# Output norm and out-projection of a hybrid decoder block taken three heads at a time, with the norm ahead of the FFN applied through a diagonal matrix and the end taken by halves

## The edit

It has eight parts. Line numbers in what stands "now" are those of the changed kernel.

1. `y` in two groups of three heads: each group has its own mean squares, power and semaphore step (`s_y6` counts to 2). The two multiplications by the norm of q go: `qeps` carries q's square sum into the epsilon, and sqrt(HD) goes into `zg`.
2. The second split of POOL waits for `s_y6` 2.
3. PE transposes and projects the first group while the second is made. The 8 `keep_clock` matmuls go. `y_tr` of the pooling part, with its copy on ACT, moves ahead of `v_new(LAST - 1)`.
4. Norm of the FFN: ACT squares by halves, and in place of scaling h and transposing it, DVE scales the identity (`rdiag`) and PE multiplies h by that diagonal.
5. `gate_up`: all h2n_hi products of a half first, then the h2n_lo products. Block 0 waits for `h2n_hi` first, and for `h2n_lo` only ahead of the latter.
6. The last `down` does one half of the output columns, then the other.
7. The end by halves: squares, gain, and at the last ACT scales and stores one half while DVE and SP do the other.
8. `keys(LAST)`, whose product is not used, goes.

```diff
# SyncE
-            sy.wait_ge(s_y6, 1)
+            sy.wait_ge(s_y6, 2)
             for h in range(3, GS):
                 g_load(h)
# GpSimd
                 if h == 0:
-                    pool.wait_ge(s_oms, 1)
-                    g.tensor_tensor(oc[:, 2, :], oc[:, 1, :], mhalf[:, 0:HEADS],
-                                    ALU.pow).then_inc(s_ort, 1)
+                    for gr in range(2):
+                        r = slice(G3 * gr, G3 * gr + G3)
+                        pool.wait_ge(s_oms, gr + 1)
+                        g.tensor_tensor(oc[:, 1, r], oc[:, 0, r], mhalf[:, r],
+                                        ALU.pow).then_inc(s_ort, 1)
+                    pool.wait_ge(s_y6, 2)
# ScalarE
-            act.wait_ge(s_h2, 2)
-            a.activation(junk[:, :], xo[:, :], ACT.Square,
-                         accum_out=hstat[:, 0:1]).then_inc(s_h2sq, 1)
+            for b in range(2):
+                r = slice(b * HALF, (b + 1) * HALF)
+                act.wait_ge(s_h2, b + 1)
+                a.activation(junk[:, r], xo[:, r], ACT.Square,
+                             accum_out=hstat[:, b:b + 1]).then_inc(s_h2sq, 1)
+            act.wait_ge(s_fh, 4)
+            act.wait_ge(s_h2rt, 2)
+            ch.link(a.activation(fin[:, HALF:], fin[:, HALF:], ACT.Copy, scale=fstat[:, 3:4]))
+            act.dma_start(out[:, HALF:], fin[:, HALF:]).then_inc(s_out, 16)
# VectorE
-                    if lv == 2:
+                    if lv == 2 and c0 + 1 < LAST:
                         keys(c0 + 1)
-            dve.wait_ge(s_osq, 2)
-            ch.link(v.tensor_tensor(oc[:, 0, :], sso[:, :], rq2[:, :], ALU.mult))
-            v.tensor_scalar(oc[:, 1, :], oc[:, 0, :], EPS * HD, None, ALU.add).then_inc(s_oms, 1)
-            dve.wait_ge(s_ort, 1)
-            ch.link(v.tensor_tensor(oc[:, 3, :], oc[:, 2, :], rq, ALU.mult))
-            for h in range(HEADS):
-                last = v.scalar_tensor_tensor(out=y[:, PT + h, :], in0=om[:, h, :],
-                                              scalar=oc[:, 3, h:h + 1], in1=zg[:, h, :], ...)
-            last.then_inc(s_y6, 1)
+            for gr in range(2):
+                dve.wait_ge(s_osq, gr + 1)
+                v.tensor_tensor(oc[:, 0, r], sso[:, r], qeps[:, r], ALU.add).then_inc(s_oms, 1)
+            for gr in range(2):
+                dve.wait_ge(s_ort, gr + 1)
+                for h in range(G3 * gr, G3 * gr + G3):
+                    last = v.scalar_tensor_tensor(out=y[:, PT + h, :], in0=om[:, h, :],
+                                                  scalar=oc[:, 1, h:h + 1], in1=zg[:, h, :], ...)
+                last.then_inc(s_y6, 1)
-            for b in range(2):
-                v.tensor_scalar(n2[:, r], xo[:, r], hstat[:, 2:3], None, ALU.mult)
+            v.tensor_scalar(rdiag[:, :], ident[:, :], hstat[:, 3:4], None,
+                            ALU.mult).then_inc(s_hn2, 1)
-            dve.wait_ge(s_down, NF)
+            dve.wait_ge(s_xo, 16 * 2)
             for b in range(2):
+                dve.wait_ge(s_down, NF + b)
                 ch.link(v.tensor_tensor(fin[:, r], ps[:, 6 + b, :], gate_f[:, r], ALU.mult))
                 v.tensor_tensor(xo[:, r], fin[:, r], xo[:, r], ALU.add).then_inc(s_fh, 1)
+                dve.wait_ge(s_fh, 2 * b + 1)
+                v.tensor_tensor(fin[:, r], xo[:, r], fgain[:, r], ALU.mult).then_inc(s_fh, 1)
# TensorE
-            keep_clock(0, 8)
             pe.wait_ge(s_y6, 1)
-            for b in range(2):
-                y_tr(b, PT + G3 * b, G3)
-            for b in range(2):
-                out_project(b, range(PT, KT)).then_inc(s_mix, 1)
+            y_tr(0, PT, G3)
+            out_project(0, range(PT, PT + G3))
+            pe.wait_ge(s_y6, 2)
+            y_tr(1, PT + G3, G3)
+            out_project(1, range(PT, PT + G3))
+            for b in range(2):
+                out_project(b, range(PT + G3, KT)).then_inc(s_mix, 1)
-                    last = t_.transpose(ps[:, b, n * P:(n + 1) * P], hn2[:, 4 * b + n, :],
-                                        ident[:, :])
+                    last = t_.matmul(ps[:, b, n * P:(n + 1) * P], xo[:, k * P:(k + 1) * P],
+                                     rdiag[:, :], start=True, stop=True)
+                    if j == 0:
+                        pe.wait_ge(s_h2hi, half + 1)
+                    for i, (n, w) in enumerate(parts):
+                        t_.matmul(ps[:, 2 + j % 3, :], h2n_hi[:, half * KH + n, :], ...)
                     if j == 0:
                         pe.wait_ge(s_h2lo, half + 1)
+                    for n in range(KH):
+                        last = t_.matmul(ps[:, 2 + j % 3, :], h2n_lo[:, half * KH + n, :], ...)
```

More of the change, by code:

```diff
@@ L985, in _ @@
             v_new(LAST - 1)
-            for gr in range(2):
-                act.wait_ge(s_o1, gr + 1)
-                a.activation(flat(om, gr), grp(5 + 2 * gr), ACT.Copy).then_inc(s_o1c, 1)
-            v_new(LAST)
             def y_copy(b, first, n_tiles):
@@ L998, in _ @@
             y_copy(0, 0, PT)
+            for gr in range(2):
+                act.wait_ge(s_o1, gr + 1)
+                a.activation(flat(om, gr), grp(5 + 2 * gr), ACT.Copy).then_inc(s_o1c, 1)
+            v_new(LAST)
             for gr in range(2):
@@ L1976, in _, with y_tr @@
                         (k_state, v_new, state_delta)[lv % 3](c0 - 2 + lv // 3)
+            def y_tr(b, first, n_tiles):
+                for n in range(n_tiles):
+                    last = t_.transpose(ps[:, b, n * P:(n + 1) * P], y[:, first + n, :], ident[:, :])
+                last.then_inc(s_ytr, 1)
             k_state(LAST - 1)
+            pe.wait_ge(s_ypool, 1)
+            pe.wait_ge(s_uf, LAST)
+            y_tr(0, 0, PT)
             v_new(LAST - 1)
@@ L1992, in _ @@
                       lambda h: Rm[:, h, :]).then_inc(s_o2, 1)
-            def y_tr(b, first, n_tiles):
-                for n in range(n_tiles):
-                    last = t_.transpose(ps[:, b, n * P:(n + 1) * P], y[:, first + n, :], ident[:, :])
-                last.then_inc(s_ytr, 1)
             def out_project(b, ks):
@@ L2036, in gate_up @@
                         pe.wait_ge(s_glo, g - G_POOL + 1)
+                    parts = [(n, w) for n in range(KH) for w in (g_lo, g_hi)]
+                    if j == 0:
+                        pe.wait_ge(s_h2hi, half + 1)
+                    for i, (n, w) in enumerate(parts):
+                        t_.matmul(ps[:, 2 + j % 3, :], h2n_hi[:, half * KH + n, :],
+                                  w[g % GS][:, n, :], start=(half == 0 and i == 0), stop=False)
                     if j == 0:
@@ L2039, in gate_up @@
                     for n in range(KH):
-                        k = half * KH + n
-                        for i, (h, w) in enumerate(((h2n_hi, g_lo), (h2n_lo, g_hi),
-                                                    (h2n_hi, g_hi))):
-                            last = t_.matmul(ps[:, 2 + j % 3, :], h[:, k, :], w[g % GS][:, n, :],
-                                             start=(k == 0 and i == 0),
-                                             stop=(k == KT - 1 and i == 2))
+                        last = t_.matmul(ps[:, 2 + j % 3, :], h2n_lo[:, half * KH + n, :],
+                                         g_hi[g % GS][:, n, :], start=False,
+                                         stop=(half == 1 and n == KH - 1))
                     last.then_inc(s_gh, 1)
@@ L2059, in down @@
                 pe.wait_ge(s_alo, j + 1)
-                for n in range(FK):
-                    for i, (h, w) in enumerate(((a_hi, d_lo), (a_lo, d_hi), (a_hi, d_hi))):
-                        for b in range(2):
-                            last = t_.matmul(ps[:, 6 + b, :], h[j % 2][:, n, :],
-                                             w[j % DS][:, n, b * HALF:(b + 1) * HALF],
-                                             start=(j == 0 and n == 0 and i == 0),
-                                             stop=(j == NF - 1 and n == FK - 1 and i == 2))
+                steps = [(n, i) for n in range(FK) for i in range(3)]
+                order = ([(b, n, i) for b in range(2) for n, i in steps] if j == NF - 1
+                         else [(b, n, i) for n, i in steps for b in range(2)])
+                for b, n, i in order:
+                    h, w = ((a_hi, d_lo), (a_lo, d_hi), (a_hi, d_hi))[i]
+                    last = t_.matmul(ps[:, 6 + b, :], h[j % 2][:, n, :],
+                                     w[j % DS][:, n, b * HALF:(b + 1) * HALF],
+                                     start=(j == 0 and n == 0 and i == 0),
+                                     stop=(j == NF - 1 and n == FK - 1 and i == 2))
+                    if j == NF - 1 and b == 0 and (n, i) == steps[-1]:
+                        last.then_inc(s_down, 1)
                 last.then_inc(s_down, 1)
```

93 lines of the change are left out of this document (48 added, 45 removed).

## The program it belongs to

```python
mod = silu(c) @ w_ada + b_ada
sh_m, sc_m, gt_m, sh_f, sc_f, gt_f = split(mod, 6)
hn = rms_norm(h, norm_mix_gain) * (1 + sc_m) + sh_m
u, qkv, z, b, a = split(hn @ w_in)
y_pool = rms_norm(pooling_mixer(u)) * pool_scale              # 256 columns
# gated DeltaNet, 6 heads of 128: q and k normalised to length 1
o = chunk_gated_delta_rule(q, k, v, g, beta)
y_gdn = rms_norm(o, o_gain) * silu(z)                         # 768 columns
h = h + gt_m * (concat([y_pool, y_gdn]) @ w_out)
hn = rms_norm(h, norm_ffn_gain) * (1 + sc_f) + sh_f
gate, up = split(hn @ w_gate_up)                              # 2 x 2816 columns
h = h + gt_f * ((silu(gate) * up) @ w_down)
return rms_norm(h, norm_final_gain)
```

## Where the time went without the edit

| | us |
|---|---|
| median of 3 runs (lowest to highest) | 627.36 (626.83 to 628.62) |
| the profiled execution's own time | 625.72 |
| its span, slowest core (core 5) | 624.2 |
| spans of the 8 cores | 605.6 to 624.2 |
| mean granted clock of TensorE, cores 5 and 7 | 0.887 and 0.917 |
| TensorE busy on core 5 | 549.8 (88%) |
| chain that ended last on core 5 | PE 63%, DVE 12%, issue 7%, DMA 7%, ACT 5% |

### Profiler output for the unedited kernel

How to read it: one execution, slowest core, us unless ns; L and a number is a source line. 1 busy time by engine, 2 the same in 40 slices (tenths; PEclk the granted TensorE clock), 3 DMA queues, 4 the chain that set the end, 5 groups by cost and what they waited for, 6 DMA issues and landing times.

```text
span 624.2 us, 14984 instructions; the slowest of 8 cores (605.6 to 624.2 us)
## 1 busy us (share of the span) xinstructions
PE 549.8 (88%) x6073; PEld 434.7 (70%) x6073; DVE 375.4 (60%) x614; ACT 216.8 (35%) x306; POOL 243.7 (39%) x143
## 2 busy tenths in 40 slices
PE   0989999998899989789989899899785979999993
PEld 0558678887677878579777676676572368888882
DVE  1488548569758987825575575375346168846422
ACT  4334341442222325120601511511342049556640
POOL 7745632331341688520460610500056003364571
PEclk9989979999799999965669999999798868888886
DMA  8968324345627650320100000001740666899910
GB/s 226 341 201 263 118 90 145 94 134 179 200 94 245 219 183 29 85 67 3 70 1 5 4 2 5 3 4 25 250 179 32 216 215 203 296 326 323 330 72 34
DMA packets 18231, 85.97 MB, mean 138 GB/s; under 512 B 2100, under 2 KB 2804, under 8 KB 12916
## 3 DMA queue, kind: packets, MB, share of 16 engines
q1 hardware_dynamic: 17312, 83.70, 40.8%
q10 hardware_dynamic: 628, 1.25, 0.7%
q0 software_dynamic: 224, 0.08, 0.1%
HBM read 84.49 MB, written 0.52 MB: 136 GB/s over the span
## 4 chain that ended last, share of the span: by engine, by line
PE 63%; DVE 12%; issue 7%; DMA 7%; ACT 5%; POOL 4%; SPq 1%; DVEq 0%; POOLq 0%; ACTq 0%
PE ps L2043 11%; PE ps L1842 8%; PE ps L1653 7%; PE ps L1767 7%; PE ps L1557 6%; DMA w_raw<-w_in 5%; PE ps L2063 5%; PE ps L1707 3%; DVE ada_acc L1183 3%; PE ps L1619 2%; PE ps L1815 2%; PE ps L2002 2%; DMA hn_f<-x_t 2%; DVE acc L1114 1%; ACT Um L948 1%
## 5 line engine op out<-in xcount | busy, mean ns | idle before, releaser
L664 POOL TENSOR_TENSOR w_lo<-w_raw,w_hi 128x1024 fp32r<-128x1024 f32 x26 | 65.3, 2523 | 117.5 <-ACT w_hi L809 117.5
L758 POOL TENSOR_TENSOR d_lo<-d_raw,d_hi 128x2048 fp32r<-128x2048 f32 x11 | 53.6, 4880 | 119.0 <-ACT d_hi L917 119.0
L1507 DVE TENSOR_TENSOR g_lo<-g_raw,g_hi 128x2048 fp32r<-128x2048 f32 x20 | 52.1, 2622 | 28.7 <-ACT g_hi L912 28.5
L1557 PE MATMUL ps<-ones,tri 128*128 128x512 bf16 x192 | 57.3, 429 | 5.0 <-ACT Um L948 2.9
L809 ACT ACTIVATE w_hi<-w_raw 128x1024 fp32r<-128x1024 f32 x26 | 27.5, 1059 | 96.1 <-DMA w_raw<-w_in 96.1
L1653 PE MATMUL ps<-hn_hi,w_lo 128*128 128x512 f32 x160 | 54.3, 421 | 3.3 <-POOL w_lo L664 3.3
L1183 DVE SCALAR_TENSOR_TENSOR ada_acc<-ada_w,cols,ada_acc 128x1024 f32<-128x1024 f32 x28 | 49.6, 1770 | 4.0 <-DMA ada_w<-w_ada 1.2
L936 ACT ACTIVATE Xq<-ps 128x192 f32<-128x192 f32 x40 | 13.3, 332 | 110.9 <-PE ps L1842 110.9
L1653 PE MATMUL ps<-hn_lo,w_hi 128*128 128x512 f32 x160 | 51.3, 403 | 0.0
L1653 PE MATMUL ps<-hn_hi,w_hi 128*128 128x512 f32 x160 | 50.7, 399 | 0.0
L1114 DVE SCALAR_TENSOR_TENSOR acc<-ps,cols,acc 128x1023 f32<-128x1023 f32 (+2 forms) x36 | 46.0, 1279 | 3.6
(11 more groups left out here) (273 smaller groups left out, 1203.1 us busy)
## 6 DMA issues: line engine op xcount, KB each, us to landing
g_raw<-w_gu SPq DMA_DIRECT2D x22, 1024.0 KB, 10.5
ada_w<-w_ada SPq DMA_DIRECT2D x32, 512.0 KB, 4.8
w_raw<-w_in SPq DMA_DIRECT2D x26, 512.0 KB, 6.4
d_raw<-w_down SPq DMA_DIRECT2D x11, 1024.0 KB, 7.1
ada_mw<-w_adam SPq DMA_DIRECT2D x8, 1024.0 KB, 11.9
hn_f<-x_t SPq DMA_DIRECT2D x8, 512.0 KB, 11.0
wo<-w_out SPq DMA_DIRECT2D x1, 4096.0 KB, 17.4
gate_m<-b_ada ACTq DMA_DIRECT2D x1, 512.0 KB, 5.5
```

The costliest lines, as they stand in the source:

```text
L664: g.tensor_tensor(w_lo[slot(t)][:, :, :], w_raw[slot(t)][:, :, :], w_hi[slot(t)][:, :, :].bitcast(F32), ALU.subtract).then_inc(s_wlo, 1)
L758: g.tensor_tensor(d_lo[j % DS][:, :, :], d_raw[j % DS][:, :, :], d_hi[j % DS][:, :, :].bitcast(F32), ALU.subtract).then_inc(s_dlo, 1)
L1507: v.tensor_tensor(g_lo[h % GS][:, :, :], g_raw[h % GS][:, :, :], g_hi[h % GS][:, :, :].bitcast(F32), ALU.subtract).then_inc(s_glo, 1)
L1557: t_.matmul(ps[:, b, :], tri[:, :].bitcast(BF16)[:, 0:P], ones[:, :].bitcast(BF16).unsqueeze(1).to_broadcast([P, 2, 2 * P]), start=True, s ...
```

## On the chip

Change in run time: -3.0%.

The changed kernel takes 609.05 us (median of 4 runs, 606.98 to 612.57), the kernel before on the same chip 627.1 us (625.44 to 628.62). The ratio is 0.9704, with an interval from 0.9661 to 0.9746: 3% faster. The forecast was 611.4 with a range from 608 to 616.5. The time lies in the range, 0.45 us under the forecast's own lower end of 609.5. Medians and ranges here take in every execution; the ratios leave out those in which the cores of a die had a lower clock than the others, which makes any of these kernels some per cent slower.

What follows compares the result with a forecast made beforehand. The prediction saw the slowest cores' chain held in the output stage, where GpSimd's second split blocks y and TensorE idles. Terms 10.2 + 1.45 + 1.9 + 0.65 + 1.8 = 16.0 us took 627.36 to 611.4, range 608 to 616.5.

Steps and rivals of the forecast that it cites:

- Term A: y and the out-projection: with y in two groups and the second split later, products end 10.2 us earlier; bounds 7.8, 10.7.
- Term B: Norm, from the last out-projection product to the first FFN matmul: halved squares, diagonal, earlier block 0; saves 1.45 us.
- Term C: Start of the FFN: first matmuls at the later pitch because the clock holds through the norm; saves 1.9 us.
- Term D: Dropping keys(LAST): two groups of matmuls go, but ACT's copy covers half; saves 0.65 us, bounds 0 and 1.2.
- Term E: The end, from the last matmul to the store's issue: work by halves takes 4.9 us instead of 6.7; saves 1.8.
- the square sums come as before, by 471.0: Output stage ahead of y: the square sums keep their old time, so group 0's power runs from 470.9.
- The clock should hold: Out-projection: TensorE's gap before it is near 1 us instead of 6.3, so records take 0.46 us, not 0.55.
- rival 4: Output stage: something else holds y, such as a late first split; only 2 to 3 us gained, about 619.5; chance 0.04.
- rival 3: Output stage: VectorE and GpSimd still meet, out-projection records take 0.55 us; 7.8 us or less there, 614 to 616; chance 0.10.
- The case without a lock: y's first three tiles run beside the second group's power, complete at 472.7; the output stage would then gain 10.6 us.
- rival 2: FFN: the stream of loads, not TensorE, sets its end; only 9.5 us gained in all, 617.9; chance 0.09.

Runs made afterwards that it cites:

- split back: Changed kernel with GpSimd's second split put back ahead of y's end (its wait for y taken out): 618.1 us, ratio 0.9812.
- transposes filled: Changed kernel with h scaled and transposed instead of the diagonal, plus 4 matmuls that feed nothing before block 0: 624.68 us in its one run.
- splits late: Changed kernel with both GpSimd subtractions behind y and the second tile's hi part copied by ScalarE: 609.02 us, ratio 0.9731.
- `keys` back: Changed kernel with keys(LAST) put back: 605.31 us, ratio 0.9683.

## Review

### Why the prediction was right, and where it missed

**The sum.** Predicted 16.0 us. Measured by stages, on cores at full clock: A 10.9, B 1.42, C 1.5, D none that shows, E 1.65, together 15.5. Core 7 gained 16.3. The difference of the medians is 18.05 us, and the interval of the ratio makes it 15.9 to 21.3, so the stages fall just short of its lower end. One thing that is above them is on the profile's slowest core the fall to 0.81 in the FFN of before (110 us against 103.5), which no core of the profile after has. Nothing hints that the change has a part in that: of the ten profiles with the changed FFN or a version of it four have the fall on two or more cores (107 to 108 us where it lasts through the FFN: split back, transposes filled, splits late, `keys` back), of the two with the FFN of before one. So what the median gained beyond the stages is most likely chance, namely which executions were compared. The prediction's own bounds fit that. Their best values add up to 10.7 + 1.8 + 1.9 + 1.2 + 2.4 = 18.0 us, which is 609.4 and not the 608 that it gives. The measured 609.05 lies in the range, but 0.3 us beyond what its terms allow.

**Term A was under-sized: 10.2, measured 10.9 as a mean and 11.5 against the core from which it was worked out** (27.97 before; 16.46 after). Its step "the square sums come as before, by 471.0" missed. That is 3.1 us after the start of `om`, when all six heads are squared. The first group's three are summed after 2.04 us (474.94 - 472.90 on core 7), and only they are waited for: its power starts at 2.35 us where the sum had 3.0. That is 0.7 of the 1.3 us. Another 0.3 is in the tiles (below), 0.1 in the step from the third tile to the first product (1.38 us where 1.5 was taken), and 0.2 in the products (10.87 us where 11.1 was). "The clock should hold" was right on seven cores. On the eighth, rival 4's condition (a late first split) came true together with a part of rival 3's price (six records at 0.75 us, the other 18 at 0.44), for 2.66 us: they were given 0.14 of the chance for the whole kernel, and took one core in eight.

**The tiles beside the power.** The prediction took a value between two cases. The case without a lock came true: the tiles ran at 0.29 us beside a power. This is against the rule cited from the Trainium skill, "SBUF — State Buffer", section "Who interferes with whom", by which the power, which reads SBUF, would have held them until 476.98. For GpSimd's copy and subtraction of 2048 columns the rule's exclusion is borne out: `y` took 1.66 us instead of 5.98 when the split alone was moved, and 5.8 us more when it was put back. Why the small power does not block is not shown.

**Term B** was right by its parts: 1.42 against 1.45, and the wait for `h2n_hi` alone 1.15 against 1.15.

**Term C** was right in mechanism. The clock held over the two gaps on all 8 cores, and three experiments show what it hangs on: with transposes it fell on 8 of 8, with a gap of 2.6 us on 5 of 8, and with four matmuls behind the transposes it held or was back 1.2 us into block 0. Its size, 1.9, came out at 1.5 between the FFNs of before and after (103.5 and 102.0), though block 0 alone gained 1.4 to 2.9. Where the difference goes is not shown. The DMA engines are full in the middle of the FFN (336 GB/s) and TensorE waits 6 us in all for splits, but core 7 kept its whole gain (2.2 us in the FFN, 1.7 of it in block 0). The fear of rival 2, that this would eat all of it, was wrong: the FFN starts 12.3 us earlier against `om`, and its length fell.

**Term D** missed: its local 0.75 us is there as worked out (0.65), but the forecast added it to the path's end without asking what lies behind it. Behind it lie pauses of 5 us in that pair, and no gain shows past them. That they swallow it is likely and not shown.

**Term E** was near: 1.74 to the first store's issue, 1.65 to the landing of the last, against 1.8, with 1.37 of it from the early half. VectorE was late by 0.95 where 0.6 was taken. The prediction's parts add up to 4.75 us and not to its 4.9; without that slip its gain would have been 1.95 and the miss larger.

### What to carry to other kernels

Before splitting a step in parts, look at what holds it up while it runs: moving one GpSimd split past VectorE's `y` gave 8.3 us by one wait. The finer stepping would have given 7 us by itself, but behind that wait it added only 2.6. When a small step runs between pauses of TensorE, ask what it does to the clock of the next stage: the diagonal cost 0.2 us of its own and gave back 1.3. And price each gain up to the next wait that ends for another reason: 0.75 us ahead of pauses of 5 showed nowhere behind them.
